# A decoder block on eight cores: weight loads, the engine of the attention masks, and the order of the gMLP's first stage are changed

## The chip, the cores and the metric

The kernel runs on the eight cores of one Trainium2 chip. Each core has a matrix engine (TensorE, PE in the profile, with its weight loads as PEld), VectorE (DVE), ScalarE (ACT), GpSimd (POOL), SyncE (SP), and 16 DMA engines that all queues share. Every core works through its queues in order; the engines meet only at semaphores. The metric is the device time in microseconds of the slowest core.

## The reference

The block takes x of 4 sequences of 4096 positions and 1024 channels. For each position:

- h = RMSNorm(x), and one projection of h to 10240 columns: u, v and a gate for branch A, q, k, v of three patterns and a gate for branch B, and two merge gates.
- Branch A, a gated MLP over chunks of 128 positions: `s = W_s v + b` with a lower-triangular 128 x 128 matrix per group of 256 channels, where v is gelu and then LayerNorm of its columns; the result is gelu(u) * s * silu(gate), projected by w_oa.
- Branch B, attention with 8 heads of 64 channels in the three patterns (window, dilation) = (128, 1), (512, 4), (2048, 16). q and k are RMS-normalised. With dilation d, query t sees keys t, t-d, ..., t-window. The three patterns' results are mixed by their softmax denominators, which is the same as adding numerators and denominators of all three and dividing once. The result is multiplied by silu(gate) and projected by w_ob.
- out = x + (sigmoid(g_a) * A + sigmoid(g_b) * B) w_out.

## The kernel before

Each core computes 2048 positions (half of a sequence) and reads the 2048 positions ahead of them (the halo; zeros for a first half) for the keys and values. All matmuls are bf16. The program is a plain Python script that emits instructions in order. Its helper `op` makes an engine wait for the writers and readers of the tiles that an instruction touches, also where they ran on the same engine, except PE behind PE. A tile is one object for these waits, whatever part of it is touched. `Pipe.submit(s1, s2, lag)` emits a task's first half now and its second half `lag` submissions later, so that PE has other work between them. `FreeList` gives out buffers in turn; there are 8 PSUM banks of 128 x 512.

The stages in order:

1. Own chunks of 128 positions are normalised (`p0_task`), transposed on PE and kept as hTo; halo chunks follow as hTh, mixed into the first two attention steps.
2. Attention: four head pairs hp (two heads, 128 columns), each with three steps (hp, p) for the patterns, twelve in all. `step_tasks(hp, p)` first issues three weight loads (q, k, v), then returns a list of tasks: q and k projections in groups of 512 positions with their RMS normalisation (`qk_task`), value projections in groups of up to four blocks of 128 keys (`v_s1`), whose result is copied from PSUM into Vaug (in turn by DVE and ACT), and eight attention tasks of two query blocks each, called pairs below. A pair's `s1`: 8 score matmuls (L448), two exponentials on ACT into a tile E of 128 x 1024 bf16 (L452, 512 columns each), two multiplications of E by the band masks (L458, 512 columns each, on DVE). Its `s2`, two submissions later: 8 value matmuls (L470) and an addition of the result to acc on DVE (L481; a copy on ACT in the first pattern, L479). There are three buffers of E.
3. Behind the third step of a head pair, `fin_tasks(hp)` loads one more weight tile, projects the gate in four groups of 512, and divides: logarithm and exponential of the denominators on ACT, products on DVE, into ybT.
4. The gMLP. First stage (a1): the 16 chunks' v columns are projected (16 matmuls of 512 columns each, L284), gelu on ACT (L608), statistics on DVE (L610, L613); `a1_ln` turns the variances of a group of four chunks into scales on ACT; then per chunk normalise (L626, DVE), 8 matmuls by the triangular matrices (L634), 8 evacuations into sT (L639, DVE). Second stage (a2): u and gate projections, and the product with sT on POOL (L687).
5. Merge (c1), with an addition on POOL (L743), and the output projection with the residual.

Weights stream through a ring of eight tiles of 128 x 8 x 128. `load_w` takes the next tile of the ring, in the order of the calls, and issues a DMA on POOL's queue (fp32 to bf16), which waits until the tile's last readers are done:

```
t_, b_ = wring[wstate["i"] % NW]
...
c.dma(POOL, t_[:, 0:rows, :], w3(src, c0, 128), writes=[b_])
```

During attention POOL's queue holds only such loads. The whole of a step's list is built, and its loads are issued, before its first task is emitted. In the main order `step_tasks(0, 0)` is called first, `fin_tasks(hp)` after the tasks of `step_tasks(hp, 2)`, and the loads of the gMLP's Wv (two of 1 MB) after the last head pair.

The order of the first gMLP stage before: projections of chunks 0 to 3; then for each further group of four its projections, followed by `a1_ln` and the four `a1_s2` (normalise, matmul, evacuate) of the group before it; at the end the last group's.

Of the kernel before, what the change touches and what calls it, by code (L numbers as in the profile page):

```python
# [5 lines left out]
F32 = mybir.dt.float32  # L6
BF16 = mybir.dt.bfloat16
ALU = mybir.AluOpType
AF = mybir.ActivationFunctionType
# [188 lines left out]
NCH = T // 128  # L198
# [4 lines left out]
COL_QKV = 3072  # L203
# [12 lines left out]
def build_program():  # L216
# [15 lines left out]
    c = Ctx(nc)  # L232
# [120 lines left out]
    def qk_task(src_fn, w_t, b_w, srcBs, n, d, gcol, dst, dstB):  # L353
# [24 lines left out]
        return lambda: pipe.submit(s1, s2, lag=1)  # L378

    def step_tasks(hp, p):  # L380
        tasks = []
        if True:
            win, d = PATTERNS[p]
            nbo = NCH // d
            LK = 128 + T // d
            cq = COL_QKV + p * 1536 + hp * 128
            wq, b_wq = load_w(cq)
            wk, b_wk = load_w(cq + 512)
            wv, b_wv = load_w(cq + 1024)
            qv = qT[:].rearrange("p (r j) -> p r j", r=d)  # L390
# [19 lines left out]
            for b0 in range(0, len(blocks), 4):  # L410
                def v_s1(b0=b0):
# [13 lines left out]
                    srcv = ps[:, 0:nb * 128].rearrange("p (b h e) -> p b h e", b=nb, h=2)  # L425
                    vstate["i"] += 1
                    if vstate["i"] % 2 == 0:
                        c.op(ACT, lambda: sc.activation(dst, srcv, AF.Copy), reads=[b_ps], writes=[b_V])
                    else:
                        c.op(DVE, lambda: ve.tensor_copy(dst, srcv), reads=[b_ps], writes=[b_V])  # L430
                    banks.put((ps, b_ps))
                tasks.append(lambda v_s1=v_s1: pipe.submit(v_s1))
            qblocks = [(r, cc) for r in range(d) for cc in range(nbo)]
            for q0 in range(0, len(qblocks), 2):
                def att(q0=q0):
# [3 lines left out]
                    def s1():  # L439
# [15 lines left out]
                        for bi, (r, cc) in enumerate(pair):  # L455
                            mk = maskH if cc == 0 else maskN
                            ev = E[:, :, bi].rearrange("p h c q -> p h (c q)")
                            c.op(DVE, lambda: ve.tensor_tensor(ev, ev, mk.rearrange("p (h x) -> p h x", h=2), ALU.mult),  # L458
                                 reads=[b_E, b_cb], writes=[b_E])
# [103 lines left out]
    A_TMP = off  # L563
    vn_pool, off = mkpool("vn", 2, [128, 1024], BF16, off)
    vgB_pool, off = mkpool("vgB", 4, [128, 1024], F32, off)
    vg_pool = FreeList(vgA_pool.free + vgB_pool.free)
    sa_pool, off = mkpool("sta", 2, [128, 64], F32, off)
    WT, b_WT, off = ar.alloc("WT", [128, 4, 128], BF16, off)
# [51 lines left out]

    def a1_s2(tc):
        G, k = tc // 4, tc % 4
        st, b_st = A1S[G]["st"]
        vg, b_vg = A1S[G]["vg"][k]
        vn, b_vn = vn_pool.get()
        c.op(DVE, lambda: ve.tensor_scalar(vn[:], vg[:], st[:, 56 + 2 * k:57 + 2 * k], st[:, 52 + k:53 + k],  # L626
                                           ALU.subtract, ALU.mult),
             reads=[b_vg, b_st], writes=[b_vn])
        vg_pool.put((vg, b_vg))
        for jb in range(2):  # L630
            ps, b_ps = banks.get()
            for jj in range(4):
                j = jb * 4 + jj
                c.op(PE, lambda: tn.matmul(ps[:, jj * 128:(jj + 1) * 128], vn[:, j * 128:(j + 1) * 128], WT[:, j // 2, :],  # L634
                                           start=True, stop=True),
                     reads=[b_vn, b_WT], writes=[b_ps], inc=(jj == 3))
            for jj in range(4):
                j = jb * 4 + jj
# [3 lines left out]
            banks.put((ps, b_ps))  # L642
        vn_pool.put((vn, b_vn))
        if k == 3:
            sa_pool.put(A1S[G]["st"])

    for tc in range(4):
        a1_s1(tc)
    for G in range(1, 4):
        for tc in range(4 * G, 4 * G + 4):  # L650
            a1_s1(tc)
        a1_ln(G - 1)
        for tc in range(4 * (G - 1), 4 * G):
            a1_s2(tc)
    a1_ln(3)
    for tc in range(12, 16):
        a1_s2(tc)

# [198 lines left out]
```

How the kernel before makes its waits and increments, by code:

```python
    def _wait(self, eng, toks):  # L60
        best = {}
        for t in toks:
            if t is None:
                continue
            sem, val, src = t
            if src is self.pe and eng is self.pe:
                continue
            k = id(sem)
            if eng.seen.get(k, 0) >= val:
                continue
            if k not in best or best[k][1] < val:
                best[k] = (sem, val)
        for k, (sem, val) in best.items():
            eng.h.wait_ge(sem, val)
            eng.seen[k] = val
# [10 lines left out]
    def op(self, eng, fn, reads=(), writes=(), inc=True):  # L86
        self._wait(eng, self._deps(reads, writes))
        ins = fn()
        if inc:
            eng.cnt += 1
            ins.then_inc(eng.sem, 1)
            tok = (eng.sem, eng.cnt, eng)
        else:
            tok = (eng.sem, eng.cnt + 1, eng)
        for b in reads:
            b.r.append(tok)
        for b in writes:
            b.w = tok
            b.r = []
        return tok
# [1 line left out]
    def dma(self, eng, out, in_, reads=(), writes=(), **kw):  # L102
        self._wait(eng, self._deps(reads, writes))
        owner = writes[0] if writes else reads[0]
        if owner.dsem is None:
            owner.dsem = self.new_sem("d_" + owner.name)
            self.dbufs.append(owner)
        owner.dcnt += 1
        eng.h.dma_start(out=out, in_=in_, **kw).then_inc(owner.dsem, 16)
        tok = (owner.dsem, 16 * owner.dcnt, None)
        for b in reads:
            b.r.append(tok)
```

## Time and profile before

| what | value |
|---|---|
| runs | 1231.48 and 1280.39 us, median 1255.94 |
| profiled execution | 1229.6 us; span of its slowest core 1227.8 us |
| spans of the eight cores | 1220.6 to 1227.8 us |
| granted TensorE clock, mean of a core | 0.891 to 0.906 |
| busy share of the span | PE 80%, PEld 45%, DVE 47%, ACT 46%, POOL 14% |
| DMA | 62.57 MB, 51 GB/s on the mean |

The profile is one execution, on its slowest core. Busy shares are means over stages with different limits, so a stage is read from its own stretch of the timeline: which engine goes from one instruction to the next without a gap, and what the others wait for. A busy PE is not PE at its peak: its clock has two levels, and the same eight matmuls take twice as long at the lower one. In timelines, instructions of one line that follow each other are merged (x8), and the brackets tell how long the engine was idle before and who released it.

### The profile page before, as it was taken

The page shows a single profiled execution, that of the slowest core. Times are in us where ns is not written, and L with a number is a line of the kernel's source. Part 1 is how long each engine was busy: PE and PEld are TensorE (multiplying, and loading weights), DVE is VectorE, ACT ScalarE, POOL GpSimd, SP SyncE. Part 2 cuts the span into 40 slices and gives each one's busy share as a digit, 9 for nine tenths or more (in the row PEclk, how much of TensorE's full clock was granted, in tenths as well). Part 3 has the DMA queues.
Part 4 walks back from the last instruction along what each step waited for, and adds up shares of the span by engine and source line. Part 5 has one row for each costly group of instructions (what it writes and reads, how often), then busy time and mean ns, then how long its engine had stood idle before and what let it go on. Part 6 is the DMA issues. An engine that isn't in the chain of part 4 may idle for free.

```text
span 1227.8 us, 21105 instructions; the slowest of 8 cores (1220.6 to 1227.8 us)
## 1 busy us (share of the span) xinstructions
PE 980.2 (80%) x7264; PEld 553.5 (45%) x7264; DVE 581.1 (47%) x905; ACT 566.1 (46%) x996; POOL 168.7 (14%) x162
## 2 busy tenths in 40 slices
PE   2458879868896898968998485435999789999998
PEld 1226456644673555735657132212444334444443
DVE  2535685554646446474465646565334212222233
ACT  2548867578566786567775431111333112111100
POOL 4000000000000000000000000001544333333200
PEclk9858969989899899989989697666999899999999
DMA  9733431121121221101002600000441683633087
GB/s 185 178 104 70 87 78 18 11 26 19 18 19 18 26 20 18 19 9 19 1 2 36 86 0 1 1 0 1 44 44 18 68 91 32 59 32 31 2 276 271
DMA packets 101623, 62.57 MB, mean 51 GB/s; under 512 B 88720, under 2 KB 92816, under 8 KB 101520
## 3 DMA queue, kind: packets, MB, share of 16 engines
q0 software_dynamic: 91728, 26.61, 22.0%
q1 hardware_dynamic: 7488, 26.23, 6.6%
q10 hardware_dynamic: 2304, 8.39, 2.2%
q8 instruction: 60, 0.98, 0.3%
q14 instruction: 43, 0.35, 0.1%
HBM read 79.44 MB, written 8.39 MB: 72 GB/s over the span
## 4 chain that ended last, share of the span: by engine, by line
PE 68%; DVE 11%; ACT 9%; issue 6%; DMA 4%; DVEq 0%; ACTq 0%; POOL 0%; SPq 0%; POOLq 0%
PE pb L284 60%; ACT E L452 3%; PE pb L470 3%; DVE sT L639 3%; DMA xt<-xo 2%; PE pb L367 2%; ACT junk L323 2%; DMA wr<-w_oa 2%; DVE hb L329 1%; DVE acc L481 1%; PE pb L448 1%; DVE vn L626 1%; DVE E L458 1%; PE pb L339 1%; PE pb L634 1%
## 5 line engine op out<-in xcount | busy, mean ns | idle before, releaser
L284 PE MATMUL pb<-hTo,wr 128*128 128x512 bf16 x1920 | 460.3, 394 | 16.0 <-DMA wr<-w_in 11.3
L284 PEld LDWEIGHTS pb<-hTo,wr 128*128 128x128 bf16 x1920 | 191.9, 101 | 250.3 <-issue 47.4
L109 POOL DMA_DIRECT2D wr<-w_in x72 | 63.9, 893 | 525.6 <-PE pb L367 226.7
L452 ACT ACTIVATE E<-pb 128x512 bf16<-128x512 f32 x192 | 112.0, 597 | 22.4 <-PE pb L448 9.2
L470 PE MATMUL pb<-E,Vaug 128*128 128x128 bf16 x768 | 69.2, 243 | 50.3 <-ACT E L452 27.8
L458 DVE TENSOR_TENSOR E<-E,cbf 128x512 bf16<-128x512 bf16 x192 | 81.7, 426 | 55.2 <-ACT E L452 44.5
L284 PE MATMUL pb<-wr,hTo 128*128 128x128 bf16 x1536 | 104.1, 221 | 0.0
L360 ACT ACTIVATE sq<-pb 128x512 bf16<-128x512 f32 (+1 forms) x120 | 69.4, 584 | 72.8 <-PE pb L284 69.7
L374 DVE SCALAR_TENSOR_TENSOR kT<-pb,cf,lr 128x512 bf16<-128x512 f32 (+1 forms) x72 | 71.6, 994 | 65.9 <-PE pb L367 34.8
L739 DVE SCALAR_TENSOR_TENSOR m<-ta,pb 128x512 f32<-128x512 f32 x32 | 22.0, 688 | 159.2 <-PE pb L284 159.2
L284 PEld LDWEIGHTS pb<-wr,hTo 128*128 128x128 bf16 x1536 | 96.4, 120 | 0.9
L470 PEld LDWEIGHTS pb<-E,Vaug 128*128 128x128 bf16 x768 | 54.2, 109 | 68.2 <-issue 63.3
L369 ACT ACTIVATE lr<-pb,cf 128x512 f32<-128x512 f32 (+1 forms) x120 | 80.7, 673 | 6.3 <-PE pb L367 6.0
L371 ACT ACTIVATE lr<-lr 128x512 f32<-128x512 f32 (+1 forms) x120 | 74.4, 620 | 11.6 <-ACT lr L369 0.7
L732 ACT ACTIVATE ta<-pb 128x512 f32<-128x512 f32 x32 | 19.1, 597 | 130.0 <-PE pb L284 130.0
L374 DVE SCALAR_TENSOR_TENSOR qT<-pb,cf,lr 128x512 bf16<-128x512 f32 x48 | 47.4, 988 | 55.1 <-ACT lr L371 28.1
L339 PE MATMUL pb<-cbf,hb 128*128 128x128 bf16 x256 | 28.3, 278 | 55.3 <-DVE hb L329 55.3
L687 POOL TENSOR_TENSOR gu<-gu,sT 128x512 f32<-128x512 f32 x32 | 40.5, 1266 | 229.3 <-ACT gu L680 229.3
L367 PE MATMUL pb<-sq,cbf 128*128 128x512 bf16 (+1 forms) x120 | 46.6, 389 | 31.7 <-DVE ybT L516 26.4
L481 DVE TENSOR_TENSOR acc<-pb,acc 128x512 f32<-128x512 f32 x64 | 68.1, 1065 | 4.4 <-PE pb L470 3.5
L634 PE MATMUL pb<-WT,vn 128*128 128x128 bf16 x128 | 15.2, 292 | 67.1 <-DVE vn L626 67.1
L329 DVE SCALAR_TENSOR_TENSOR hb<-xt,st,gbc 128x1024 bf16<-128x1024 f32 x32 | 41.1, 1283 | 57.0 <-ACT st L327 57.0
(75 smaller groups left out, 1139.9 us busy)
## 6 DMA issues: line engine op xcount, KB each, us to landing
wr<-w_in POOLq DMA_DIRECT2D x72, 256.0 KB, 5.4
xt<-xo SPq DMA_DIRECT2D x16, 512.0 KB, 10.5
xt<-xh SPq DMA_DIRECT2D x16, 512.0 KB, 3.6
xf<-xo ACTq DMA_DIRECT2D x16, 512.0 KB, 5.2
out<-ot SPq DMA_DIRECT2D x16, 512.0 KB, 4.8
Wv<-w_in POOLq DMA_DIRECT2D x2, 1024.0 KB, 9.0
wr<-w_oa POOLq DMA_DIRECT2D x8, 256.0 KB, 5.8
wout<-w_out POOLq DMA_DIRECT2D x2, 1024.0 KB, 14.2
```

Source lines behind the costliest of these rows:

```text
L109: eng.h.dma_start(out=out, in_=in_, **kw).then_inc(owner.dsem, 16)
L284: c.op(PE, lambda kc=kc: tn.matmul(ps, lhs_fn(kc), rhs_fn(kc), start=(kc == 0), stop=(kc == nk - 1)), reads=reads, writes=[pbuf], inc=(kc ...
L329: c.op(DVE, lambda: ve.scalar_tensor_tensor(hb[:], xt[:], st[:, 2:3], gbc_t[:], ALU.mult, ALU.mult), reads=[b_xt, b_st, b_gbc], writes=[b_hb])
L360: c.op(ACT, lambda: sc.activation(sq[:, 0:n], ps[:, 0:n], AF.Square), reads=[b_ps], writes=[b_sq])
L367: c.op(PE, lambda: tn.matmul(ps2[:, 0:n], bdones, sq[:, 0:n], start=True, stop=True), reads=[b_sq, b_cb], writes=[b_ps2])
L369: c.op(ACT, lambda: sc.activation(lr[:, 0:n], ps2[:, 0:n], AF.Ln, bias=eps64_c, scale=1.0), reads=[b_ps2, b_cf], writes=[b_lr])
L371: c.op(ACT, lambda: sc.activation(lr[:, 0:n], lr[:, 0:n], AF.Exp, scale=-0.5), reads=[b_lr], writes=[b_lr])
L374: c.op(DVE, lambda: ve.scalar_tensor_tensor(dst, pv_, gcol, rv_, ALU.mult, ALU.mult), reads=[b_ps, b_lr, b_cf], writes=[dstB])
L452: c.op(ACT, lambda: sc.activation(E[:, h].rearrange("p b c q -> p (b c q)"), sb[h][0][:], AF.Exp, scale=8.0), reads=[sb[h][1]], writes=[b_E])
L458: c.op(DVE, lambda: ve.tensor_tensor(ev, ev, mk.rearrange("p (h x) -> p h x", h=2), ALU.mult), reads=[b_E, b_cb], writes=[b_E])
L470: c.op(PE, lambda: tn.matmul(po[:, o_:o_ + 128], Vaug[:, blk, h, :], E[:, h, bi, pc, :], start=(pc == 0), stop=(pc == 1)), reads=[b_V, b_E ...
L481: c.op(DVE, lambda: ve.tensor_tensor(av, ov, av, ALU.add), reads=[b_po, b_acc], writes=[b_acc])
```

## The change

Four edits:

- `step_w` loads a step's three weight tiles once and keeps them; `step_tasks` takes its own from there and then loads those of the following step. The gate's load in `fin_tasks` stays as it is.
- All value copies from PSUM into Vaug are on DVE.
- The masks' multiplications are on POOL.
- In the first gMLP stage the eight first chunks are projected ahead; then each group does `a1_ln`, its four normalises, and per chunk the matmuls, the projections and statistics of the chunk eight later, and the evacuation. vn has 4 buffers (2 before), sta 3 (2 before).

```diff
+    def step_w(hp, p):
+        if (hp, p) not in stepw:
+            cq = COL_QKV + p * 1536 + hp * 128
+            stepw[(hp, p)] = (load_w(cq), load_w(cq + 512), load_w(cq + 1024))
+        return stepw[(hp, p)]
...
-            wq, b_wq = load_w(cq)
-            wk, b_wk = load_w(cq + 512)
-            wv, b_wv = load_w(cq + 1024)
+            (wq, b_wq), (wk, b_wk), (wv, b_wv) = step_w(hp, p)
+            nxt = hp * 3 + p + 1
+            if nxt < 12:
+                step_w(nxt // 3, nxt % 3)
...
-                    vstate["i"] += 1
-                    if vstate["i"] % 2 == 0:
-                        c.op(ACT, lambda: sc.activation(dst, srcv, AF.Copy), reads=[b_ps], writes=[b_V])
-                    else:
-                        c.op(DVE, lambda: ve.tensor_copy(dst, srcv), reads=[b_ps], writes=[b_V])
+                    c.op(DVE, lambda: ve.tensor_copy(dst, srcv), reads=[b_ps], writes=[b_V])
...
-                            c.op(DVE, lambda: ve.tensor_tensor(ev, ev, mk.rearrange("p (h x) -> p h x", h=2), ALU.mult),
+                            c.op(POOL, lambda: gp.tensor_tensor(ev, ev, mk.rearrange("p (h x) -> p h x", h=2), ALU.mult),
...
-    for tc in range(4):
+    for tc in range(8):
         a1_s1(tc)
-    for G in range(1, 4):
+    for G in range(4):
+        a1_ln(G)
         for tc in range(4 * G, 4 * G + 4):
-            a1_s1(tc)
-        a1_ln(G - 1)
-        for tc in range(4 * (G - 1), 4 * G):
-            a1_s2(tc)
-    a1_ln(3)
-    for tc in range(12, 16):
-        a1_s2(tc)
+            a1_norm(tc)
+        for tc in range(4 * G, 4 * G + 4):
+            pss = a1_spatial(tc)
+            if tc + 8 < NCH:
+                a1_s1(tc + 8)
+            a1_evac(tc, pss)
```

`a1_norm`, `a1_spatial` and `a1_evac` are the three parts of the former `a1_s2`, with the same instructions.

## Rows read from the trace of the kernel before

**Rows 1.** Timeline of step (2,2)'s attention: start us, us, engine, line, operation.

```profile
517.92 0.95 DVE L458 TENSOR_TENSOR E<-E,cbf 128x512 bf16<-128x512 bf16 x2 [3.15 <-ACT E L452]
...
519.02 1.01 PE L470 MATMUL pb<-E,Vaug 128*128 128x128 bf16 x8 [2.35 <-ACT E L452]
...
526.92 0.61 PE L470 MATMUL pb<-E,Vaug 128*128 128x128 bf16 x8 [0.57 <-DVE E L458]
```

**Rows 2.** Groups by line and shape: busy us, mean ns; idle before, releasers.

```profile
L452 ACT ACTIVATE E<-pb 128x512 bf16<-128x512 f32 x192 | 112.0, 597 | 22.4 <-PE pb L448 9.2 <-DVE E L458 3.2 <-ACT E L452 0.4
...
L458 DVE TENSOR_TENSOR E<-E,cbf 128x512 bf16<-128x512 bf16 x192 | 81.7, 426 | 55.2 <-ACT E L452 44.5 <-DVE E L458 0.9
...
L481 DVE TENSOR_TENSOR acc<-pb,acc 128x512 f32<-128x512 f32 x64 | 68.1, 1065 | 4.4 <-PE pb L470 3.5
...
L430 DVE CAST Vaug<-pb 128x512 bf16<-128x512 f32 x32 | 22.1, 689 | 41.9 <-PE pb L284 41.9
```

**Rows 3.** Timeline of POOL alone, with its weight loads.

```profile
9.13 7.02 POOL L109 DMA_DIRECT2D wr<-w_in  x8
...
417.22 0.88 POOL L109 DMA_DIRECT2D wr<-w_in  x1 [7.84 <-PE pb L367]
...
982.01 2.73 POOL L743 TENSOR_TENSOR mT<-m,m2c 128x512 bf16<-128x512 f32 x2
```

**Rows 4.** Timeline of the gate projection and head-pair end behind step (2,2).

```profile
527.36 1.89 PE L284 MATMUL pb<-hTo,wr 128*128 128x512 bf16 x8
...
547.47 0.58 PE L367 MATMUL pb<-sq,cbf 128*128 128x512 bf16 x1 [8.69 <-DVE ybT L516]
```

**Rows 5.** Waits: engine, line, what it waited for, us in total, times, longest.

```profile
PE pb L284 <- DMA wr<-w_in: 11.3, 3, 8.7
```

**Rows 6.** Timeline of the gMLP's first stage.

```profile
701.92 30.14 PE L284 MATMUL pb<-Wv,hTo 128*128 128x512 bf16 x128
...
734.88 0.81 DVE L626 TENSOR_SCALAR vn<-vgA,sta 128x1024 bf16<-128x1024 f32 x1 [0.84 <-ACT sta L619]
...
736.43 3.54 DVE L639 SCALAR_TENSOR_TENSOR sT<-pb,cf,cst 128x128 f32<-128x128 f32 x8 [0.74 <-PE pb L634]
739.88 0.80 DVE L626 TENSOR_SCALAR vn<-vgA,sta 128x1024 bf16<-128x1024 f32 x1
...
844.82 5.55 PE L284 MATMUL pb<-hTo,wr 128*128 128x512 bf16 x13
```

**Rows 7.** Groups by line and shape: what POOL computes.

```profile
L743 POOL TENSOR_TENSOR mT<-m,m2c 128x512 bf16<-128x512 f32 x32 | 40.7, 1273 | 115.2 <-DVE m2c L741 115.0
L687 POOL TENSOR_TENSOR gu<-gu,sT 128x512 f32<-128x512 f32 x32 | 40.5, 1266 | 229.3 <-ACT gu L680 229.3
...
L296 POOL MEMSET Vaug<- 128x8192 bf16 x1 | 6.9, 6944 | 0.0
```

**Rows 8.** Timeline of PE, value products of steps (0,0) and (0,1).

```profile
110.87 0.61 PE L470 MATMUL pb<-E,Vaug 128*128 128x128 bf16 x8 [2.47 <-DVE E L458]
...
120.10 0.61 PE L470 MATMUL pb<-E,Vaug 128*128 128x128 bf16 x8
...
162.83 1.01 PE L470 MATMUL pb<-E,Vaug 128*128 128x128 bf16 x8
...
175.33 1.01 PE L470 MATMUL pb<-E,Vaug 128*128 128x128 bf16 x8 [0.41 <-DVE E L458]
```

**Rows 9.** Timeline of PE behind step (3,1)'s attention.

```profile
621.24 3.62 PE L284 MATMUL pb<-hTo,wr 128*128 128x512 bf16 x8
```

**Rows 10.** DMA issues, from the page: line, queue, count, KB each, us to landing.

```profile
wr<-w_in POOLq DMA_DIRECT2D x72, 256.0 KB, 5.4
```

**Rows 11.** Stretches: us; busy us by engine, clock, DMA share, GB/s.

```profile
15.00:20.00 5.00, 0.77 (x8) 0.77 (x8) 1.96 (x2) 4.57 (x10) 1.16 (x2) 1.00 1.31 156
```

**Rows 12.** DMA queues, from the page: packets, MB, share of 16 engines' span.

```profile
q0 software_dynamic: 91728, 26.61, 22.0%
```

**Rows 13.** Groups by line and shape: the statistics of the first stage.

```profile
L610 DVE BATCH_NORM_STATS2 sta<-vgA 128x6 f32<-128x512 f32 x16 | 11.1, 694 | 14.2 <-ACT vgA L608 14.1
```

More of the change, by code:

```diff
@@ L378, in qk_task @@
         return lambda: pipe.submit(s1, s2, lag=1)
+    stepw = {}
+    def step_w(hp, p):
[3 more added lines that the diff above has]
+        return stepw[(hp, p)]
     def step_tasks(hp, p):
@@ L385, in step_tasks @@
             LK = 128 + T // d
-            cq = COL_QKV + p * 1536 + hp * 128
-            wq, b_wq = load_w(cq)
-            wk, b_wk = load_w(cq + 512)
-            wv, b_wv = load_w(cq + 1024)
+            (wq, b_wq), (wk, b_wk), (wv, b_wv) = step_w(hp, p)
+            nxt = hp * 3 + p + 1
+            if nxt < 12:
+                step_w(nxt // 3, nxt % 3)
             qv = qT[:].rearrange("p (r j) -> p r j", r=d)
@@ L563, in build_program @@
     A_TMP = off
-    vn_pool, off = mkpool("vn", 2, [128, 1024], BF16, off)
+    vn_pool, off = mkpool("vn", 4, [128, 1024], BF16, off)
     vgB_pool, off = mkpool("vgB", 4, [128, 1024], F32, off)
     vg_pool = FreeList(vgA_pool.free + vgB_pool.free)
-    sa_pool, off = mkpool("sta", 2, [128, 64], F32, off)
+    sa_pool, off = mkpool("sta", 3, [128, 64], F32, off)
     WT, b_WT, off = ar.alloc("WT", [128, 4, 128], BF16, off)
@@ L619, in a1_ln, with a1_norm @@
         c.op(ACT, lambda: sc.activation(st[:, 52:56], st[:, 48:52], AF.Exp, scale=-0.5), reads=[b_st], writes=[b_st])
-    def a1_s2(tc):
+    A1V = {}
+    def a1_norm(tc):
         G, k = tc // 4, tc % 4
@@ L624, in a1_s2 @@
         vg, b_vg = A1S[G]["vg"][k]
-        vn, b_vn = vn_pool.get()
+        vn, b_vn = A1V[tc] = vn_pool.get()
         c.op(DVE, lambda: ve.tensor_scalar(vn[:], vg[:], st[:, 56 + 2 * k:57 + 2 * k], st[:, 52 + k:53 + k],
@@ L629, in a1_s2, with a1_spatial @@
         vg_pool.put((vg, b_vg))
+        if k == 3:
+            sa_pool.put(A1S[G]["st"])
+    def a1_spatial(tc):
+        vn, b_vn = A1V[tc]
+        pss = []
         for jb in range(2):
@@ L636, in a1_s2, with a1_evac @@
                      reads=[b_vn, b_WT], writes=[b_ps], inc=(jj == 3))
+            pss.append((ps, b_ps))
+        vn_pool.put(A1V[tc])
+        return pss
+    def a1_evac(tc, pss):
+        for jb in range(2):
+            ps, b_ps = pss[jb]
             for jj in range(4):
@@ L642, in a1_s2 @@
             banks.put((ps, b_ps))
-        vn_pool.put((vn, b_vn))
-        if k == 3:
-            sa_pool.put(A1S[G]["st"])
-    for tc in range(4):
+    for tc in range(8):
         a1_s1(tc)
-    for G in range(1, 4):
+    for G in range(4):
+        a1_ln(G)
         for tc in range(4 * G, 4 * G + 4):
-            a1_s1(tc)
-        a1_ln(G - 1)
-        for tc in range(4 * (G - 1), 4 * G):
-            a1_s2(tc)
-    a1_ln(3)
-    for tc in range(12, 16):
-        a1_s2(tc)
+            a1_norm(tc)
[4 more added lines that the diff above has]
+            a1_evac(tc, pss)
     yaT, b_yaT, _ = ar.alloc("yaT", [128, 8, T], BF16, P_BASE)
```

## The prediction

> **What bounds the kernel now.** I read the timeline of one attention step first, then the groups by line, then the queue of POOL, then the head-pair ends and the gMLP's first stage, because the change touches these four. In step (2,2) the two masks of pair 0 start at 517.92 on DVE, the value product of pair 0 at 519.02 on PE, that of pair 5 at 526.92 [rows 1]: 7.90 us for five pairs. The reader should see who sets this pace. A pair costs DVE two masks, 0.95 us together, and one addition to acc of 1.07 us [rows 1, 2], about 2 us; ACT needs two exponentials of 0.60 us. PE waits for masks and exponentials, not they for PE. POOL computes nothing here.
>
> POOL's queue holds only weight loads during attention, and it runs far ahead of the program: the load for head pair 2's gate projection is issued at 417.22 and used at 527.36 [rows 3, 4], 110 us later. Over the whole span PE waits 11.3 us in three waits for weights of w_in [rows 5]. That is all that earlier loads could give back, wherever these waits lie.
>
> Behind a head pair's last step, four gate projections start (527.36), and a chain of ACT and DVE work over acc ends so late that PE stands 8.69 us before the next head pair's first normalisation product at 547.47 [rows 4]. Whatever delays the gate projections delays that chain one for one.
>
> The gMLP's first stage runs from 701.92 to 844.82, 142.9 us [rows 6]. Up to 734.88 PE feeds it; from then on a chunk goes through normalise (0.81), PE's product, evacuation (3.54) in strict turn, 5.00 us from one normalise to the next (734.88 to 739.88), and the projections of the next four chunks stand in separate blocks during which DVE mostly waits.
>
> **The change, part by part.** The masks' price on POOL decides. No row shows a bf16 multiply there. The nearest are POOL's two-input operations on tiles of the same 512 columns, 1266 ns all fp32 and 1273 ns with a bf16 result [rows 7]: the result's type costs nothing, so I take the same for bf16 inputs. Two that follow each other take 2.73 us [rows 3]; the second mask of a pair also waits for the first, since both write the tile E, so 2.75 us a pair. From below the bound is POOL's memset, 6944 ns for 8192 columns [rows 7], 0.43 us for 512, even with the 0.43 us on DVE [rows 2]; from above I allow a sixth more than 2.75, 3.2 us a pair, for waits between dependent POOL operations that no row shows.
>
> With 2.75 us POOL is the slowest engine of the pair, and three buffers of E let the rest run ahead by at most three pairs: POOL's rate becomes the attention's. *First pair*: 2.75 in place of 0.95, plus 1.8 us. *Pairs 0 to 5*: 13.75 in place of 7.90, plus 5.85. That is 7.65 us in each of ten steps that look like (2,2), 76.5 us. Steps (0,0) and (0,1) are slower today, because halo chunks are mixed in: 9.23 us from 110.87 to 120.10 and 12.50 us from 162.83 to 175.33 [rows 8]; they lose 6.3 and 3.1 us. Together **plus 86**.
>
> *Pairs 6 and 7* are hidden in part: PE runs the next step's projections between their products. Pair 7's masks end 5.5 us behind pair 5's, PE comes there after about 5.1 us at full clock and later at the half clock, where eight matmuls take 3.62 us [rows 9] instead of 1.89 [rows 4]; PE will be idle for more of the attention and will more often come out of it at the low one of its two clock levels. I put 1.5 us on each of the eight steps that are followed by projections: **plus 12** (0 to 27).
>
> *The gate projection's weights.* This load is not prefetched by the change; it is issued where the head pair's end is built, so in POOL's order it now stands behind all masks of the step before. Its cover, POOL's idleness, is gone. The load starts when pair 7's masks end, 5.5 us behind pair 5's, and lands 5.4 us later [rows 10]; PE, which today starts the projection 0.7 us after those of pair 5, now starts 10.2 us later, and after that wait it starts at the half clock, up to 1.7 us more, of which I take 1.4 since some ends start low today. Queued behind this wait on PE are the value products of pairs 6 and 7 and the other gate projections; DVE's last additions to acc and the ACT chain wait for those. 11.6 us four times: **plus 46**. Behind it POOL issues the three loads of a later step, or the gMLP's Wv: PE needs these more than 20 us later, so they cost nothing; if that cover went, each would cost its landing.
>
> *The prefetch itself* moves three loads a step earlier in the program. Today they are early anyway, so I take 0 (at most 11, [rows 5]); with masks in the queue it only keeps these loads from becoming late, by issuing them before a step's masks. At the start, POOL issues six loads before the first masks where it issued eight in a row at 9.13 [rows 3]; the DMA engines are full there (share 1.31) [rows 11]. The queue's 91728 packets [rows 12] are some 90 loads of 1024, and its 22.0% of 1227.8 us is then 3.0 us a load, so 0 to 6 us are to be had: **minus 3**.
>
> *Value copies*: 36 copies move from ACT to DVE, 0.69 us each [rows 2], each behind 32 matmuls of PE; DVE waits for PE there (41.9 us before 32 copies). 0; if DVE were late with the last one, 0.7 us a step.
>
> *The gMLP's first stage.* The eight chunks up to 734.88 stay. Then four normalises follow each other (3.4 us a group with their gaps), and a chunk's evacuation (3.54, with its gap 3.6) waits for no normalise. In groups 0 and 1 the statistics of one later chunk stand before each evacuation, two of 0.69 [rows 13], with the closing step and gaps some 1.8 us: 5.4 us a chunk. PE needs 3.8 us for a chunk's projections (30.14 for eight) and the small product, about 4, so DVE sets the pace. Sum: the first chunk's fill and table load 5, eight chunks 43, eight without statistics 29, four times 3.4 is 14: DVE ends at about 826. PE is free for the next stage when the last spatial product has gone, about 11 us before, at 815, against 844.82: **minus 29**. If PE's clock halves there, some 7.6 us a chunk would rule in two groups and leave about minus 12.
>
> Sum: 86 + 12 + 46 - 3 - 29 = **plus 112**. The profiled execution took 1229.6 us (span 1227.8), close to the lower of the two runs and 2.1% under their median of 1255.94. 1229.6 + 112 = **1342 us**.
>
> **The rivals.** *The mask is cheap on POOL* (this one is not slower). The place is the pair of masks: at up to 0.85 us for one, 1.7 us a pair, POOL hardly falls behind what ACT, DVE and PE need for a pair, which is the point where it stops deciding. Then first pairs cost 12 x 0.75 = 9, the five pairs 10 x 0.6 = 6, the gate loads 4 x 9.5 = 38 (two pairs 3.4, landing 5.4, less 0.7, clock 1.4), the gMLP and start give 32: plus 21, 1251 us; with 0.5 us a mask about 1230. For it: bf16 is half the bytes, and DVE does this mask in 426 ns; the memset rate. Against it: two rows at 1.27. The Trainium skill (GPSIMD Engine Reference, 4.1 Engine selection) speaks for a price near this: two-input elementwise work is "~2× slower" there than on VectorE. By that rule the estimate from 426 ns is 0.85 us a mask, and the sum 1251 us; by the fp32 rows it is three times DVE's, and the sum 1342. I stay with the rows, since they are this engine's own durations. 13%.
>
> *A middle price*, 1.05 us a mask, 2.1 us a pair: first pairs 14, five pairs 10 x 2.6 = 26 and 1 for step (0,0), tails 6, gate loads 4 x 10.3 = 41, minus 32: plus 56, 1286 us. 12%.
>
> *Dependent masks wait for each other*, 3.2 us a pair: first pairs 27, five pairs 10 x 8.1 + 6.8 + 3.5 = 91, tails 8 x 2.4 = 19, gate loads 4 x 12.5 = 50, minus 32: plus 155, 1385 us. For it: nothing today waits for POOL on POOL. 12%.
>
> *The change gains what it names*: weights would have to be late today, and masks free. The loads' times and waits [rows 3 to 5] speak against the first. Under 1205 us: 2%.
>
> **How the numbers follow.** My forecast has 61%, its own range 1305 to 1375 (masks at 1.15 to 1.4 us, gMLP gain 12 to 29). The range reaches from the upper half of the middle price to the dearer waits, 1262 to 1400; it leaves out the cheap mask, the last rival and the ends of two others, a little under 2 in 10. Two per cent, about 25 us, is what a measurement of this kernel can tell from no change. Faster by more: 3% (the last rival and the cheapest masks). Within: 10%. Slower: 87%.
>
> **What would show it.** In the profile of the changed kernel: the masks as a POOL group of 192 with a mean near 1270 ns; value products of a step 2.75 us apart, each waiting for a POOL mask; a wait of PE for a weight load, about 8 us, at the start of each of the four gate projections; no wait for weights at the other steps; first gMLP stage of about 114 us. I am wrong if the masks' mean is below 0.9 us, if the gate loads are issued before the step's last mask, or if the gMLP stage stays above 130 us.

## The result, and the profile after

The changed kernel takes 1323.24 us on the median against 1231.68 us for the kernel before: a ratio of 1.0759 [1.0744, 1.0774]. A few runs of both kernels were disturbed and took longer (up to 1403.81 and 1336.43 us); this ratio, and every ratio below, is one of the undisturbed runs alone. The profiled execution took 1322.66 us against 1229.6 before: slower by 93 us, where 112 were forecast. Its span is 1321.3 us on core 0; the span before was 1227.8 us on core 4, so the two traces differ by 93.5 us, and the ledger below is made between them.

The page of the changed kernel: busy time of each engine with its share of the span, then the chain of work that ended last, by engine.

```profile
PE 1011.6 (77%) x7264; PEld 571.8 (43%) x7264; DVE 535.2 (41%) x749; ACT 550.6 (42%) x960; POOL 390.1 (30%) x354
...
PE 65%; ACT 9%; POOL 8%; DVE 7%; issue 5%; DMA 4%; DVEq 0%; ACTq 0%; POOLq 0%; SPq 0%
```

No engine became busier than PE, and POOL is busy for 30% of the span. That is the mean over all stages; read it in the stage. The groups of POOL's computing by line and shape (busy us, mean ns; idle before) are the answer to [rows 2, 7]:

```profile
L462 POOL TENSOR_TENSOR E<-E,cbf 128x512 bf16<-128x512 bf16 x192 | 220.8, 1167 | 527.5 <-ACT E L456 513.4 <-POOL E L462 0.4
...
L759 POOL TENSOR_TENSOR mT<-m,m2c 128x512 bf16<-128x512 f32 x32 | 40.7, 1273 | 113.1 <-DVE m2c L757 112.9
```

A mask takes 1167 ns on POOL where DVE took 426. Step (2,2) and the gate projection behind it, in the timeline after (start us, us), answer to [rows 1, 4]:

```profile
594.95 19.30 POOL L462 TENSOR_TENSOR E<-E,cbf 128x512 bf16<-128x512 bf16 x16 [37.60 <-ACT E L456]
...
597.54 0.61 PE L474 MATMUL pb<-E,Vaug 128*128 128x128 bf16 x8 [3.76 <-POOL E L462]
...
609.69 1.01 PE L474 MATMUL pb<-E,Vaug 128*128 128x128 bf16 x8 [0.86 <-ACT E L456]
...
614.19 3.58 POOL L109 DMA_DIRECT2D wr<-w_in  x4
619.05 0.14 PEld L284 LDWEIGHTS pb<-hTo,wr 128*128 128x128 bf16 x2 [8.62 <-issue]
619.47 3.19 PE L284 MATMUL pb<-hTo,wr 128*128 128x512 bf16 x7 [8.76 <-DMA wr<-w_in]
...
641.02 0.59 PE L367 MATMUL pb<-sq,cbf 128*128 128x512 bf16 x1 [8.68 <-DVE ybT L520]
```

The first three masks of the step on POOL, each by itself:

```profile
594.95 1.15 POOL L462 TENSOR_TENSOR E<-E,cbf 128x512 bf16<-128x512 bf16 x1 [37.60 <-ACT E L456]
596.24 1.15 POOL L462 TENSOR_TENSOR E<-E,cbf 128x512 bf16<-128x512 bf16 x1
597.35 1.15 POOL L462 TENSOR_TENSOR E<-E,cbf 128x512 bf16<-128x512 bf16 x1
```

Read them in this order. All 16 masks of the step follow each other on POOL, 19.30 us from the first to the end of the last, which is 2.41 us a pair: a mask takes 1.15 us here, the second one of a pair begins 0.14 us behind the first, which it depends on, and the next pair's first begins as the former ends; the value products of pairs 0 and 5 stand 12.15 us apart (597.54 to 609.69), five times that pace, where they stood 7.90 us apart. The brackets before the later products name an exponential of ACT. It belongs to a pair further on, and its scores stand behind the former value product in PE's queue; POOL alone waits for nobody from its first mask to its last, so POOL sets the pace. Then the load of the gate's weights (the first of the four at 614.19) is issued when the last mask has ended, and PE stands 8.76 us for it by the bracket, some 0.4 less in truth: of the eight products seven are in the record, and the first one's weights go into PE at 619.05. The head-pair end's own wait of PE, 8.68 us for DVE's ybT, is what it was (8.69 [rows 4]).

How busy the engines are in these pairs, in the columns of [rows 11] (PE, PEld, DVE, ACT, POOL, clock, DMA share, GB/s), in the kernel after:

```profile
593.50:609.70 16.20, 7.43 (x91) 5.30 (x86) 5.66 (x6) 8.77 (x16) 13.89 (x13) 0.67 0.00 0
609.70:624.80 15.10, 6.34 (x31) 3.34 (x33) 2.09 (x2) 2.45 (x3) 7.78 (x8) 0.56 0.73 71
```

and in the kernel before:

```profile
517.30:526.90 9.60, 6.38 (x80) 4.64 (x81) 7.92 (x16) 7.75 (x14) 0.01 (x1) 0.82 0.28 27
526.90:531.30 4.40, 4.38 (x33) 2.51 (x34) 4.19 (x7) 2.67 (x4) 0.00 (x0) 1.00 0.00 0
```

The first row of each holds the first pair's masks and the five pairs behind it. Before, DVE was the busiest engine there (7.92 of 9.60 us); after, POOL goes from mask to mask from 594.95 on, and DVE's share falls to a third. The second rows of both hold the way from pair 5's value product to pair 7's: 15.1 us in place of 4.4, mostly POOL's last masks and the transfer, with PE at a granted clock of 0.56.

PE's waits after, in us, times and longest; the first answers to [rows 5]:

```profile
PE pb L284 <- DMA wr<-w_in: 45.6, 5, 10.7
...
PE pb L474 <- POOL E L462: 60.5, 22, 4.0
```

Four of the five waits for weights are the head-pair ends (8.8 to 10.7 us, 38.9 together). The fifth, 6.7 us at 1061.75, is in the merge, where the three of [rows 5] were too (from 966.80 on): no step of the attention waited for weights before, and none but the ends does now.

The gMLP's first stage after, PE, DVE and one gelu of ACT, answers to [rows 6]:

```profile
827.99 7.30 PE L284 MATMUL pb<-Wv,hTo 128*128 128x512 bf16 x26 [0.22 <-issue]
...
859.91 2.98 DVE L632 TENSOR_SCALAR vn<-vgA,sta 128x1024 bf16<-128x1024 f32 x4 [0.48 <-ACT sta L623]
866.78 0.69 DVE L614 BATCH_NORM_STATS2 sta<-vgA 128x6 f32<-128x512 f32 x1 [3.89 <-ACT vgA L612]
867.56 0.60 ACT L612 ACTIVATE vgA<-pb 128x512 f32<-128x512 f32 x1 [0.89 <-DVE sta L614]
868.33 0.69 DVE L614 BATCH_NORM_STATS2 sta<-vgA 128x6 f32<-128x512 f32 x1 [0.86 <-ACT vgA L612]
869.13 0.21 DVE L617 BATCH_NORM_AGGREGATE sta<-sta 128x2 f32<-128x12 f32 x1
869.25 3.52 DVE L658 SCALAR_TENSOR_TENSOR sT<-pb,cf,cst 128x128 f32<-128x128 f32 x8
...
875.16 3.51 DVE L658 SCALAR_TENSOR_TENSOR sT<-pb,cf,cst 128x128 f32<-128x128 f32 x8
...
924.50 9.00 DVE L658 SCALAR_TENSOR_TENSOR sT<-pb,cf,cst 128x128 f32<-128x128 f32 x20
...
943.90 6.27 PE L284 MATMUL pb<-hTo,wr 128*128 128x512 bf16 x27 [0.43 <-DVE sT L658]
```

The stage goes from 827.99 to 943.90, 115.9 us, against 142.9. The four normalises stand together, and an evacuation (3.5 us) waits for none; a chunk takes 5.91 us (869.25 to 875.16). New gaps show: 3.89 us at the head of a group and 0.86 us in each chunk, where the statistics of a later chunk, emitted ahead of the evacuation, wait for ACT's gelu; the gelu of a chunk's second half had itself waited for the statistics of the first half (867.56).

The ledger between the two traces, forecast and measured. Per step, the first score product, the value products of pairs 0, 5 and 7, and the next step's first score product are the marks.

| term | forecast us | measured us |
|---|---|---|
| first scores earlier (107.79 to 106.40) | -3 | -1.4 |
| attention to pair 5: first pairs +15.8, five pairs +52.0 | +86 | +67.8 |
| pair 5 to pair 7, eight steps with projections behind | +12 | +9.5 |
| the same, four head-pair ends (13.8, 11.4, 10.8, 12.4) | +46 | +48.4 |
| projections between the steps (prefetch, value copies) | 0 | +1.7 |
| gMLP, first stage | -29 | -27.0 |
| second stage to the end | 0 | -5.6 |
| sum | +112 | +93.4 |

Much of the last term is the choice of cores: the two profiles are of cores 4 and 0, and within one run this stretch differs from core to core by 5 to 7 us (376.1 to 383.0 before, 374.7 to 380.1 after). Its mean over the eight cores falls by 2.7 us; why is open. The first term is within that scatter too: over the cores the first score product comes between 104.4 and 108.4 us before, and between 103.8 and 107.8 after.

### The profile page after: what moved, and what is told of

The parts are those of the page before. It is cut to its first block, busy times and chain, and to the rows that moved or that the text cites. A ratio compares the mean times of both kernels' runs of the same rounds, so it can differ in the third digit from the quotient of the medians.

```text
span 1321.0 us, 21220 instructions; the slowest of 8 cores (1310.5 to 1321.3 us)
## 1 busy us (share of the span) xinstructions
PE 1011.6 (77%) x7264; PEld 571.8 (43%) x7264; DVE 535.2 (41%) x749; ACT 550.6 (42%) x960; POOL 390.1 (30%) x354
## 4 chain that ended last, share of the span: by engine, by line
PE 65%; ACT 9%; POOL 8%; DVE 7%; issue 5%; DMA 4%; DVEq 0%; ACTq 0%; POOLq 0%; SPq 0%
PE pb L284 57%; POOL E L462 8%; PE pb L474 4%; ACT E L456 3%; DVE sT L658 3%; DMA wr<-w_in 2%; DMA xt<-xo 2%; PE pb L367 2%; ACT junk L323 2%; PE pb L452 1%; DVE hb L329 1%; DVE sta L614 1%; PE pb L339 1%; ACT acc L483 1%; ACT lr L369 1%
## 5 line engine op out<-in xcount | busy, mean ns | idle before, releaser
L284 PE MATMUL pb<-hTo,wr 128*128 128x512 bf16 x1920 | 472.2, 401 | 52.3 <-DMA wr<-w_in 47.3
L462 POOL TENSOR_TENSOR E<-E,cbf 128x512 bf16<-128x512 bf16 x192 | 220.7, 1167 | 527.3 <-ACT E L456 513.2
L474 PE MATMUL pb<-E,Vaug 128*128 128x128 bf16 x768 | 87.1, 283 | 105.3 <-POOL E L462 59.2
L474 PEld LDWEIGHTS pb<-E,Vaug 128*128 128x128 bf16 x768 | 68.5, 127 | 128.3 <-issue 124.9
L284 PE MATMUL pb<-wr,hTo 128*128 128x128 bf16 x1536 | 104.2, 221 | 0.0
L759 POOL TENSOR_TENSOR mT<-m,m2c 128x512 bf16<-128x512 f32 x32 | 40.7, 1271 | 113.8 <-DVE m2c L757 113.8
## 6 DMA issues: line engine op xcount, KB each, us to landing
wout<-w_out POOLq DMA_DIRECT2D x2, 1024.0 KB, 12.1
```

The costliest lines, as they stand in the source:

```text
L284: c.op(PE, lambda kc=kc: tn.matmul(ps, lhs_fn(kc), rhs_fn(kc), start=(kc == 0), stop=(kc == nk - 1)), reads=reads, writes=[pbuf], inc=(kc ...
L462: c.op(POOL, lambda: gp.tensor_tensor(ev, ev, mk.rearrange("p (h x) -> p h x", h=2), ALU.mult), reads=[b_E, b_cb], writes=[b_E])
L474: c.op(PE, lambda: tn.matmul(po[:, o_:o_ + 128], Vaug[:, blk, h, :], E[:, h, bi, pc, :], start=(pc == 0), stop=(pc == 1)), reads=[b_V, b_E ...
```

## The experiments

The theory: the masks' pace on POOL, and the gate load queued behind them, cost about 125 us together; the gMLP's order gives 27 back; the prefetch gains nothing of its own, but shields the steps' loads from the masks. The main rival: part of the loss is something else (loads on a fuller POOL queue, copies on DVE, a lower clock), and the masks' price is not the pace.

**Masks back on DVE** (the changed kernel, one edit):

```diff
-                            c.op(POOL, lambda: gp.tensor_tensor(ev, ev, mk.rearrange("p (h x) -> p h x", h=2), ALU.mult),
+                            c.op(DVE, lambda: ve.tensor_tensor(ev, ev, mk.rearrange("p (h x) -> p h x", h=2), ALU.mult),
```

> The changed kernel with the masks' multiplications back on DVE; prefetch, value copies and the gMLP's order stay as changed. Theory (the masks on POOL are the whole loss, by their own rate and by holding up the gate's load): all of the attention's 69 us, the tails' 9 and the head-pair ends' 48 come back, the gMLP's gain stays; 1322 - 126 = about 1197 us, ratio to the kernel before about 0.973. In its profile no wait of PE for a gate load. Rival (moving the value copies to DVE, or the order of the loads, costs something of its own): 1210 us or more, with longer steps than before where copies run.

Measured: 1196.47 us, ratio to the kernel before 0.9731 [0.9708, 0.9754]. The masks' engine alone is worth 126.8 us (1323.24 less 1196.47), and it hits the expectation to 0.5 us. PE's timeline in step (2,2):

```profile
511.35 0.84 PE L452 MATMUL pb<-qT,kT 64*128 64x128 bf16 x24
514.37 0.61 PE L474 MATMUL pb<-E,Vaug 128*128 128x128 bf16 x8 [2.18 <-DVE E L462]
```

The first pair takes 3.02 us from score to value product, 0.18 less than before (3.20): the step's last value copy no longer stands on ACT ahead of the exponentials, which begin 0.53 us behind the first score product, 0.71 before.

**The gMLP's order alone on the kernel before** (the change's hunk on `a1_norm`, `a1_spatial`, `a1_evac` and its loop, with the buffers of vn and sta):

```diff
+    for tc in range(8):
+        a1_s1(tc)
+    for G in range(4):
+        a1_ln(G)
+        for tc in range(4 * G, 4 * G + 4):
+            a1_norm(tc)
...
```

> The kernel before with one edit, the gMLP's first stage in the new order with its buffers. Theory: the stage from the first Wv product to the next stage's first product falls from 142.9 to about 116 us and nothing else moves: 1229.6 - 27 = about 1203 us, ratio about 0.978; and it stands within 5 us of the changed kernel with its masks back on DVE, since prefetch and value copies are worth nothing by themselves. Rival (the next stage gives it back, since its product with sT waits for the last evacuation): 1215 us or more.

Measured: 1202.81 us, 0.9783 [0.976, 0.9807]; the stage takes 116.5 us. So 26 to 27 us are this edit's. The run with the masks on DVE, which adds the prefetch and the value copies to this one, is 6.3 us faster, a little more than the 5 that the expectation allowed: those two gain little when POOL's queue is empty of masks. Three of these us lie in the steps' first pairs, where the copies were; the rest was not traced to either edit.

**The masks alone on the kernel before**:

```diff
-                            c.op(DVE, lambda: ve.tensor_tensor(ev, ev, mk.rearrange("p (h x) -> p h x", h=2), ALU.mult),
+                            c.op(POOL, lambda: gp.tensor_tensor(ev, ev, mk.rearrange("p (h x) -> p h x", h=2), ALU.mult),
```

> The kernel before with one edit, the masks on POOL; loads stay where they were, each step's at its own head. Theory (with masks in POOL's queue the prefetch is what keeps the weights early, so without it eight more steps wait for their weights behind the masks of the step before, 8 to 9 us each, as the gate's do): 1229.6 + 126 + 70 = about 1425 us, ratio about 1.16. Rival (the prefetch is worth nothing even then, since PE has pairs 6 and 7 to finish): 1355 us, ratio 1.10.

Measured: 1413.65 us, 1.1498 [1.1469, 1.1528], about 11 us less than expected and far from the rival. PE's waits, and its timeline behind two of the steps:

```profile
PE pb L284 <- DMA wr<-w_in: 107.9, 13, 10.8
```

```profile
344.80 3.57 PE L284 MATMUL pb<-hTo,wr 128*128 128x512 bf16 x8 [10.83 <-DMA wr<-w_in]
...
400.42 3.57 PE L284 MATMUL pb<-hTo,wr 128*128 128x512 bf16 x8 [8.08 <-DMA wr<-w_in]
```

Without the prefetch not the four head-pair ends alone but eight of the steps wait for weights too; the thirteenth wait (8.6 us) is in the merge. The twelve in the attention are 99.4 us, where the changed kernel has 38.9: the difference of some 60 us is what the prefetch is worth once the masks stand in POOL's queue. The times agree: this run is 90.4 us slower than the changed kernel, of which 26 to 27 are the gMLP's order. The prefetch repairs a large part of what another part of the same change breaks.

**The gate load moved up** (the changed kernel; the load is issued at the head of step (hp,2), ahead of its masks):

```diff
...
+            if p == 2:
+                gatew[hp] = load_w(COL_BG + hp * 128)
...
-        wb, b_wb = load_w(COL_BG + hp * 128)
+        wb, b_wb = gatew[hp]
```

> The changed kernel with one more load moved: the gate's weights of a head pair are loaded with the loads at the head of its third step, so ahead of that step's masks on POOL. Theory (PE's wait at the four head-pair ends is for this load and nothing else): the time from pair 5's to pair 7's value product in those steps falls from 15.1 to 18.2 us to 6 to 7.5 us, 4 x 10 us less, about 1283 us, ratio about 1.043. Rival (PE would wait for pair 7's masks anyway, so only the landing of 5 to 6 us is saved): 1300 us.

Measured: 1290.96 us, 1.0501 [1.0471, 1.053]. The four ends fall from 18.2, 15.7, 15.1 and 17.5 us (pair 5 to pair 7) to 7.0, 6.0, 5.7 and 7.0, 40.9 us together, as the theory says; the kernel gained only 32. Most of the rest turned into a new wait, on DVE behind the last head pair; rows of this run:

```profile
588.05 2.83 PE L284 MATMUL pb<-hTo,wr 128*128 128x512 bf16 x8
```

```profile
787.62 1.48 DVE L584 TENSOR_TENSOR wm<-aws,cbf 128x128 bf16<-128x128 f32 x4 [6.58 <-DMA aws<-aws]
```

The first gate product follows pair 5's value product (587.24) with no wait. But the small load of the triangular weights aws, on SP's queue, now lands 8.5 us after its issue, where it took 2.6 in the changed kernel. Here it is issued at 778.93, 7.5 us behind POOL's second Wv load of 1 MB (771.42) and behind four weight loads (772.28 to 774.87), the last of which lands only at 792.3; in the changed kernel it is issued at 821.40, 18 us behind that Wv load (803.20), since the late gate held the end back, and the last of the weight loads has landed 1.2 us earlier.

**One mask of 1024 columns** in place of two of 512, where both blocks of a pair have the same mask (19 of 24 pairs of a head pair), on the changed kernel:

```diff
...
+                        if mks[0] == mks[1]:
+                            ev = E[:].rearrange("p h b c q -> p (h b) (c q)")
+                            c.op(POOL, lambda: gp.tensor_tensor(ev, ev, bass.AP(cb_t, mks[0], [pcb, [0, 4], [1, 256]]), ALU.mult),
+                                 reads=[b_E, b_cb], writes=[b_E])
...
```

> The changed kernel with a pair's two masks as one POOL instruction of 1024 columns wherever both blocks use the same mask (19 of 24 pairs). Theory (POOL's price is per column; an instruction's fixed part is near its 0.1 us for a one-column memset, and the gap between two dependent masks 0.08 us): a 1024-column mask takes about 2.2 us, a pair 2.25 instead of 2.41, some 12 us less in all, about 1310 us. Rival (half of the 1.17 us is fixed, so a fused mask takes about 1.75 us): 1270 us.

Measured: 1297.71 us, 1.0546 [1.0529, 1.0562], between the two expectations. POOL's groups:

```profile
L463 POOL TENSOR_TENSOR E<-E,cbf 128x1024 bf16<-128x1024 bf16 x76 | 159.0, 2118 | 158.5 <-ACT E L457 158.4
...
L469 POOL TENSOR_TENSOR E<-E,cbf 128x512 bf16<-128x512 bf16 x40 | 46.5, 1163 | 359.6 <-ACT E L457 356.7
```

Twice 1163 less 2118 is 0.21 us: that much of a mask does not depend on its columns, and the other 512 columns cost 0.96 us, 1.87 ns a column. Five pairs shrink from 12.15 to 10.5 us in the steps of the first and third pattern (11.2 in the second, which has fewer equal masks): the pace follows POOL's time, so POOL sets it. With no fixed part at all 512 columns would still cost 0.96 us there (an estimate from these two rows), over twice DVE's 0.43.

**The inputs of POOL's addition in the merge rounded to bf16** (line 759 of the changed kernel, tiles m1 and m2c), to see whether the input type makes the price:

```diff
-    m1_pool, off = mkpool("m1", 2, [128, 512], F32, off)
-    m2c_pool, off = mkpool("m2c", 2, [128, 512], F32, off)
+    m1_pool, off = mkpool("m1", 2, [128, 512], BF16, off)
+    m2c_pool, off = mkpool("m2c", 2, [128, 512], BF16, off)
```

> The changed kernel, with the two inputs of the merge's addition on POOL rounded to bf16 (they were fp32); same shape of 512 columns, result bf16 as before. If the input type sets POOL's price, the addition takes about what a mask takes, 1152 ns (median of the 512-column masks) in place of 1270; if it doesn't, it stays at about 1270 and the masks' lower price is one of the multiplication or of its place. The time of the whole kernel is to stay within 5 us of 1323, since that addition is waited for by DVE's products, not the reverse.

Measured: 1321.98 us in one run, and

```profile
L759 POOL TENSOR_TENSOR mT<-m,m2c 128x512 bf16<-128x512 bf16 x32 | 37.0, 1157 | 116.0 <-DVE m2c L757 115.8 <-POOL mT L759 0.2
```

1157 ns in place of 1273: the addition with bf16 inputs takes what a mask takes. The input type is worth 0.12 us in 512 columns, not nothing and not a half.

**One mask of a pair on DVE, one on POOL**, with the gate load moved up; the two halves of E are separate for the waits:

```diff
...
-                            c.op(POOL, lambda: gp.tensor_tensor(ev, ev, mk.rearrange("p (h x) -> p h x", h=2), ALU.mult),
-                                 reads=[b_E, b_cb], writes=[b_E])
+                            c.op((DVE if bi == 0 else POOL), lambda: (ve if bi == 0 else gp).tensor_tensor(ev, ev, mk.rearrange("p (h x) -> p h x", h=2), ALU.mult),
+                                 reads=[b_E.half[bi], b_cb], writes=[b_E.half[bi]])
...
```

> The kernel with the gate's load early, and of each pair's two masks one on DVE and one on POOL, each with its own half of E in the waits. Theory (POOL is harmful only because it sets the pace; with one mask of 1.17 us a pair it is below ACT's 1.29 and DVE's 0.45 + 1.07): pairs at 1.6 to 1.8 us, five pairs in 7 to 8 us instead of 12.1, total about 1200 us, ratio 0.976. Rival (a DVE mask reads two tiles from SBUF while POOL reads there, and one waits for the other): DVE's masks or POOL's take longer than 0.43 and 1.17 us on the mean, five pairs in 9 to 10 us, 1225 us or more.

Measured: 1193.85 us, 0.9699 [0.9682, 0.9716]. The groups, two instructions of step (2,2), and two of step (1,2):

```profile
L467 POOL TENSOR_TENSOR E<-E,cbf 128x512 bf16<-128x512 bf16 x96 | 127.9, 1348 | 488.7 <-ACT E L461 487.9
L467 DVE TENSOR_TENSOR E<-E,cbf 128x512 bf16<-128x512 bf16 x96 | 51.5, 539 | 50.7 <-ACT E L461 50.0 <-issue 0.2
```

```profile
513.57 0.42 DVE L467 TENSOR_TENSOR E<-E,cbf 128x512 bf16<-128x512 bf16 x1
513.61 1.40 POOL L467 TENSOR_TENSOR E<-E,cbf 128x512 bf16<-128x512 bf16 x1
```

```profile
371.64 1.15 POOL L467 TENSOR_TENSOR E<-E,cbf 128x512 bf16<-128x512 bf16 x1
371.76 1.31 DVE L467 TENSOR_TENSOR E<-E,cbf 128x512 bf16<-128x512 bf16 x1 [0.16 <-issue]
```

Both masks get longer when they run side by side (539 for 426 ns, 1348 for 1167), and yet five pairs take 6.9 to 7.7 us in the ten steps that look like (2,2): at 1.35 us a pair POOL is no longer the slowest. Is it better than all masks on DVE? By the time of the kernel that is not shown: 1193.85 us against 1196.47, with ratios whose intervals overlap. In the trace the first pairs and the five pairs of the twelve steps take 126.3 us together, 10.0 less than with the masks on DVE (136.3), and the way from the last value product to the gMLP is 6.6 us longer, for aws comes late here too (DVE waits 7.3 us). That the 10 us are the mask's move and not the waits by halves of E, which came with it, was not tested.

**The gMLP's gaps closed** (masks on DVE; the evacuation ahead of the later chunk's statistics, and the two halves of a v tile separate for the waits):

```diff
-            if tc + 8 < NCH:
-                a1_s1(tc + 8)
             a1_evac(tc, pss)
+            if tc + 8 < NCH:
+                a1_s1(tc + 8)
...
-                 reads=[b_ps], writes=[b_vg])
+                 reads=[b_ps], writes=[b_vg.half[n]])
...
```

> The changed kernel with masks on DVE, and in the gMLP's first stage each chunk's evacuation emitted ahead of the later chunk's statistics, and the two halves of a v chunk kept apart in the waits, so that gelu of the second half doesn't wait for the statistics of the first. Theory (DVE sets this stage's pace, and stands 4.6 us at the head of the first two groups and 0.86 us in each of their eight chunks for no need): the stage falls from 116 to about 102 us, the total to about 1183 us, ratio 0.962. Rival (PE at its lower clock sets the pace of these groups as soon as DVE is quicker): the stage stays above 110 us, 1190 us or more.

Measured: 1183.85 us, 0.9623 [0.9608, 0.9638]; the stage takes 104.2 us, 12.1 less than with the masks on DVE alone. DVE's timeline:

```profile
743.49 1.48 DVE L618 BATCH_NORM_STATS2 sta<-vgA 128x6 f32<-128x512 f32 x2
745.08 0.21 DVE L621 BATCH_NORM_AGGREGATE sta<-sta 128x2 f32<-128x12 f32 x1
745.20 3.50 DVE L662 SCALAR_TENSOR_TENSOR sT<-pb,cf,cst 128x128 f32<-128x128 f32 x8
748.62 1.48 DVE L618 BATCH_NORM_STATS2 sta<-vgA 128x6 f32<-128x512 f32 x2
```

In these chunks the gaps before the statistics are gone, and a chunk takes 5.13 us (743.49 to 748.62) in place of 5.91. The two edits were not run one by one.

**The edits of the last runs together**: the split masks, the early gate load, the finer gMLP, and two small edits, the first pattern's copy of the result to acc on DVE and the merge's first weights loaded ahead:

```diff
-                            c.op(ACT, lambda: sc.activation(av, ov, AF.Copy), reads=[b_po], writes=[b_acc])
+                            c.op(DVE, lambda: ve.tensor_copy(av, ov), reads=[b_po], writes=[b_acc])
...
+        if j == 7:
+            c1_load(0)
```

> All that the findings point to in one kernel: gate's load early, one mask of a pair on each of DVE and POOL, the first pattern's copy to acc on DVE instead of ACT, the finer gMLP stage, and the first merge weights loaded before the last gMLP column. Theory (the gains add: 1200 for the split, 14 less for the gMLP, 8 for the copy, 6 to 8 for the merge weights): about 1170 us, ratio 0.953. Rival (ACT and DVE are so close in a pair that moving the copy gains nothing, and contention of DVE and POOL takes the rest): 1190 us or more.

Measured: 1168.44 us, 0.9493 [0.9476, 0.951]. That is 15.4 us less than with the masks on DVE and the finer gMLP (1183.85); what each of the four other edits gives was not run by itself. One wait stands out, DVE's for aws again:

```profile
686.03 1.48 DVE L593 TENSOR_TENSOR wm<-aws,cbf 128x128 bf16<-128x128 f32 x4 [6.95 <-DMA aws<-aws]
```

**The same with aws and bsb loaded ahead of head pair 1**, into memory that is free by then:

```diff
...
+    c.dma(SP, aws_t[:], aws, writes=[b_aws])
+    c.dma(SP, bsb_t[:], bsb, writes=[b_bsb])
     for hp in range(1, 4):
...
-    c.dma(SP, aws_t[:], aws, writes=[b_aws])
-    c.dma(SP, bsb_t[:], bsb, writes=[b_bsb])
```

> The all-together version (one mask on DVE and one on POOL, gate load first, gMLP finer), and the two small loads of the gMLP's triangular weights and biases on SP's queue issued before head pair 1 instead of behind the last head pair. If DVE's 6.95 us wait for aws in that version stands on the path into the gMLP's first stage, the wait goes and about 6 to 7 us with it: 1168.4 - 6.5 = about 1162 us. Rival: the first Wv load, which was issued at the same time, is late as well and ends the wait 1 to 2 us earlier only: 1166 us or more, with PE waiting for Wv in the place of DVE for aws.

Measured: 1162.75 us, 0.9454 [0.9428, 0.9481]: as expected, and no wait for Wv took its place. It beats both kernels. A wait of PE that is left there, on core 7:

```profile
676.89 1.47 DVE L595 TENSOR_TENSOR wm<-aws,cbf 128x128 bf16<-128x128 f32 x4
678.59 0.35 PEld L600 LDWEIGHTS pb<-cbf,wm 128*128 128x128 bf16 x4 [16.91 <-issue]
678.62 0.59 PE L600 MATMUL pb<-cbf,wm 128*128 128x128 bf16 x4 [16.44 <-DVE wm L595]
```

PE stands 16.44 us behind the last head pair, since wm is emitted behind the last products of DVE on ybT. This wait is old: it was 16.8 us in the kernel before and 17.2 in the changed one. To form wm earlier was not tried.

## Why the prediction was right, and which term was mis-sized

**The bound.** Right. The masks' price on POOL is the pace of attention: 192 masks in the group, 16 of a step one behind the other, five pairs in five times the pair's price, and 126.8 us back with the masks on DVE. The wrong-if conditions did not come: the mean is above 0.9 us, the gate load is behind the last mask, the gMLP stage is under 130 us.

**The mis-sized term: a pair's masks, 2.75 us forecast, 2.41 us measured.** In six pairs of ten steps that is 0.34 x 60 = 20 us, and the attention term missed by 18 (86 against 68). The failing sentence is "the result's type costs nothing, so I take the same for bf16 inputs". The rounded addition shows what the input type alone is worth: 1157 ns in place of 1273, so 0.23 us for two. Another 0.05 us came from the example: of the two additions of [rows 3] the first took 1317 ns, above the mean of its group. The wait between two operations of which the second depends on the first was read rightly, 0.14 us in [rows 3] as between the masks of a pair; but from pair to pair nothing depends, and the next mask begins 0.04 us before the recorded end of the last. That and 0.02 us of rounding make up the rest. Since the wait is 0.14 us and not more, the rival of dearer waits between dependent POOL operations fell: it needed 3.2 us a pair.

The Trainium skill (GPSIMD Engine Reference, 4.1 Engine selection) puts two-input elementwise work on GpSimd at "~2× slower" than on VectorE. The trace does not agree for this shape and type: 1167 over 426 ns is 2.7 times, and the measurement decides. The estimate by the rule was 0.85 us a mask and 1251 us in all; by the fp32 rows it was 1342. The measured 1323 lies much nearer to the rows. In the price of one mask the margin was narrow: 1.15 us, on the median, is the lower end of what the forecast's own range allowed (1.15 to 1.4).

**The gate loads.** Right in place, mechanism and size: 46 forecast, 48.4 measured. That the size came out so well is partly luck, since two small misses nearly cancel. Pair 7's masks end earlier than I had them, since a pair costs 2.41 us, and the weights land sooner: in step (2,2) PE's first gate weights begin 9.36 us behind pair 5's product (619.05 against 609.69), where before the products began 0.44 us behind it (527.36 [rows 4], against 526.92 [rows 1]), and over the four ends this delay is 9.9 us on the mean, not 10.2. What follows that start cost more than I had put down for the half clock, 2.2 us an end in place of 1.4: the granted clock is 0.56 in this stretch against 1.00 before, and the first eight gate products take about 3.6 us (seven of them 3.19) where eight took 1.89.

**The tails.** 12 forecast, 9.5 measured, as the cheaper pair makes it.

**The prefetch and the copies.** 0 forecast, 1.7 measured between the steps. That the prefetch "only keeps these loads from becoming late" was right, and the masks alone put its price at some 60 us of waits. Of the 11 us that I named as the most to be had from earlier loads none lay in the attention. The three loads behind the gate's (614.19) are used much later, as forecast.

**The start.** 1.4 of 3 us, and even these are not shown: the cores of one run differ by 4 us in it.

**The gMLP.** 29 forecast, 27.0 measured, 26 alone. I had 5.4 us a chunk with statistics; it is 5.91, for a reason that I had not read in the code: the statistics of one half of a chunk and the gelu of the other half are in each other's way (0.86 us a chunk, 868.33), since a v tile is one object for the waits.

**What I did not see** is that POOL's queue is not the only one that the end of attention collides with: SP's small load lands with or without delay according to what POOL issues next to it. DVE waits 0.7 us for it in the changed kernel, whose gate load is late anyway, and 6.6 us as soon as that was mended.

## What to carry to other kernels

An engine that looks idle because it only issues transfers is not free: compute put into its queue delays every load behind it by what is left of that compute, so price the queue with the instruction. Take the price of an operation from rows of the same input type as well as the same shape, and compare it with the pace of the stage, not with the engine's share of the span: two masks a pair on POOL lost 127 us against masks on DVE; one a pair, with the gate load moved up, took 10 us out of the attention's pairs, and gave most of them back to a small load that then came late. When a wait is mended, look at once for the small transfer that had been hidden behind it.

## What the runs showed of the hardware that was not expected

- Masks on DVE and on POOL slow each other. In the run with split masks the 37 DVE masks that began with no POOL mask running took 426 ns on the mean, the 59 that began inside one took 610 ns, the longest 1376 ns; the one at 371.76 took 1.31 us, beside a POOL mask of the usual 1.15 that had begun 0.12 us earlier. The other way round, the POOL mask at 513.61, 0.04 us behind a DVE mask, took 1.40 us, while the DVE mask took its usual 0.42. In the changed kernel four of DVE's 32 normalisations of x (hb, two inputs) took 1.85 to 1.91 us, each beside a POOL mask; before, all took 1.27 to 1.29. The Trainium skill (SBUF — State Buffer, Who interferes with whom) says that a VectorE instruction with two SBUF inputs contends with a GpSimd instruction that reads SBUF, and that issue order decides which of the two blocks. These rows agree with it: the one that starts later pays.
- POOL's two-input operation on 128 x 512: 1273 ns with fp32 inputs, 1157 to 1167 ns with bf16, about 0.21 us of a mask not depending on its columns, against 426 ns on DVE for the mask.
- Between two masks on POOL of which the second depends on the first lie 0.14 us; between two that do not depend on each other there is no gap.
- A 256 KB load on SP's queue (aws) lands 2.5 to 2.8 us behind its issue when the loads on POOL's queue have landed before (seven traces, those of both kernels among them), and 5.9 to 9.3 us behind it when loads of 256 KB and more, issued there 4 to 10 us before, are still on their way (five traces).
